# Norms as products with a diagonal matrix, squares taken from PSUM, and modulation products moved into the MLP

### What is the reference?

```python
def rmsnorm(x, g):                       # every norm named below
    return x * rsqrt(mean(x * x, -1) + EPS) * g

def first_block(x, ...):
    proj = rmsnorm(x, g_pre_mix) @ w_in
    o_a, o_b = rmsnorm(attention_a(proj), g_out_a), rmsnorm(attention_b(proj), g_out_b)
    h = x + rmsnorm(concat([o_a, o_b]) @ w_o, g_post_mix)
    a = relu(rmsnorm(h, g_pre_mlp) @ w_up)
    h = h + rmsnorm((a * a) @ w_down, g_post_mlp)
    gate = sigmoid(h @ w_ple_gate + b_ple_gate)
    return h + rmsnorm(gate * (p @ w_ple_proj), g_post_ple)

def second_block(x, c, ctx, c_ctx, ...):
    h_lat, h_ctx = x, ctx
    for layer in range(2):
        shift, scale, gate = split(silu(c) @ w_mod + b_mod, 3)      # one set for latents, one for context
        u = rmsnorm(h, norm[layer]) * (1 + scale) + shift           # for both token sets
        # layer 0: cq, ckv = u @ ...; q = rmsnorm(cq) @ w_uq; kv = rmsnorm(ckv) @ w_ukv; attention, mLSTM
        # layer 1: gated linear attention and neighbourhood attention
        h = h + gate * mixer(u)                                     # the context only in layer 0
    return rmsnorm(h_lat, final_norm)
```

### What does the change do?

A norm no longer writes a scaled copy of its tile. GpSimd makes a 128x128 diagonal matrix of the tile's factors, and the product of the tile with it, on TensorE, transposes and scales at once. Sums of squares are taken by half or by tile, for `post_mix`, `post_mlp`, `cq` and `ckv` straight from PSUM, and factors are made tile by tile. The residual is added as one operation per tile on VectorE, with the gain applied to the halves before the factor is known. Modulation products 1, 2 and 3 move into the MLP, after its 3rd, 5th and 7th `up` product. The third weight slot ends earlier, so the context is loaded and its two tiles are normed between the halves of the last gate product. The norm ahead of layer 1 is interleaved with the end of `out01` and with `gv`, whose order with `gqk` is swapped. The first load is in two parts.

```diff
...
     mods(0, 1)
     for c in range(8):
         fm(f"up{c}", "w_up", c * 512, c * 512 + 512)
-        if c == 0:
-            mods(1, 2)
+        if c in MLP_MODS:
+            mods(MLP_MODS[c], 1)
         if c:
             for h in range(2):
                 one(f"down{c - 1}.{h}", "w_down", 4 * c - 4, 4 * c, h * 512, h * 512 + 512)
...
 PLAIN = [name for name, _ in CHUNKS if name[:3] == "mod" or name in ("uq0", "uq1", "ukv")]
 SPLIT = [name for name, _ in CHUNKS if name not in PLAIN]
 SPLIT_NO = {name: p for p, name in enumerate(SPLIT)}
-FIRST_BLOCK = NUMBER["pg1.1"] + 1
+FIRST_BLOCK = NUMBER["pg0.0"] + 1
...
         self.full_n, self.empty_n = [0] * 8, [0] * 8
         self.uses = {}
         self.gemm, self.turn, self.outp = Ring(0, 1, 2, 7), Ring(4, 5), Ring(6, 7)
-        self.mod_ring, self.up_ring = Ring(2, 6, 3, 6, 3, 6, 3, 6, 6, 6, 6, 3), Ring(4, 5, 6, 7)
+        self.mod_ring, self.up_ring = Ring(2, 3, 6, 3, 6, 6, 6, 6, 3), Ring(4, 5, 6, 7)
         self.w_used = Count(self.sem("weights_used"))
         self.freed = {}
-        self.xn_freed = {}
...
     def col(self, name, j0=0, n=None):
         c0, w = COLS[name]
         return self.cols[:, c0 + j0:c0 + (w if n is None else j0 + n)]
+    def diag(self, name, i):
+        return self.rtmp[:, i, :] if name == "ckv" else self.xn[:, i // 2, 768 + P * (i % 2):768 + P * (i % 2) + P]
     def stat(self, n=1):
         self.stat_at += n
...
             t.wait_ge(*mark)
         nb = min(4, width // P - j0)
         for j in range(nb):
-            m = t.transpose(u.ps[:, j * P:(j + 1) * P], src[:, (j0 + j) * P:(j0 + j + 1) * P], K.ident)
+            o, x = u.ps[:, j * P:(j + 1) * P], src[:, (j0 + j) * P:(j0 + j + 1) * P]
+            m = t.transpose(o, x, K.ident) if diag is None else t.matmul(o, x, diag, start=True, stop=True)
         m.then_inc(K.full[u.b], 1)
         if pair:
             u.n = K.pairs
     return K.full[u.b], u.full
-def te_norm_turn(K, name, n, width, pair=True):
-    for i in range(n):
-        at = SCALED[name] + i
-        ready = [(K.sem("scaled_pool" if i % 2 else "scaled_act"), at // 2 + 1)]
-        K.xn_freed[at] = te_turn(K, (name, i), K.xn[:, i % 2, 0:width], width, ready, pair)
-def te_mods(K, m):
+def te_norm_turn(K, name, srcs, width, pair=True, first=0, stands=lambda i: []):
+    for i, src in enumerate(srcs, first):
+        te_turn(K, (name, i), src, width, stands(i) + [(K.sem("diag"), DIAGS[name] + i + 1)], pair, K.diag(name, i))
+def te_mods(K, m, ring=None):
     t = K.t
-    u = te_bank(K, K.mod_ring.next(), ("mod", m))
+    u = te_bank(K, (ring or K.mod_ring).next(), ("mod", m))
     for kc in range(2):
...
+    te_norm_turn(K, "b", [K.o_tm[:, i, 512:1024] for i in range(2)], 512)
     t.wait_ge(*K.turned(("b", 1, 0)))
     for c in range(2):
         te_fill(wo[c], 8)
     K.note["wo_done"] = K.freed["wo1.1"]
-    for m in (0, 1, 2):
-        te_mods(K, m)
-    te_norm_turn(K, "mlp", 2, D)
+    te_mods(K, 0)
+    te_norm_turn(K, "mlp", [K.H[:, 2, :], K.H[:, 3, :]], D)
...
                                          start=(k + j == 0), stop=(k == KT - 1 and j == 2))
                 m.then_inc(K.full[u.b], 1)
                 K.freed[chunk] = K.full[u.b], u.full
+        if c in MLP_MODS:
+            te_mods(K, MLP_MODS[c], K.up_ring)
         if c:
             sl = (c - 1) % 2
             hid = [x[:, 4 * sl:4 * sl + 4, S:2 * S] for x in K.uT]
                         m.then_inc(*K.w_used.tick())
                         K.freed[chunk] = K.w_used.now()
             K.note["hidden", c - 1] = K.freed[f"down{c - 1}.1"]
-    te_mods(K, 3)
 def te_ple(K):
             m.then_inc(K.full[u.b], 1)
             K.freed["ple"] = K.full[u.b], u.full
     for i in range(2):
-        te_turn(K, ("h", i), K.H[:, 2 + i, :], D, [(K.sem("residual_added_pool" if i == 0 else "residual_added"), 2)])
-    te_tm(K, "pg0", range(2), lambda i: [K.turned(("h", i, 1))])
+        te_turn(K, ("h", i), K.H[:, 2 + i, :], D, [(K.sem("residual_added"), 3 + i)])
+    te_tm(K, "pg0", (2, 3), lambda i: [K.turned(("h", i - 2, 1))])
     te_modulation_columns(K, 0)
-    te_tm(K, "pg1", range(2), lambda i: [])
+    te_tm(K, "pg1", (2, 3), lambda i: [], between=lambda: te_norm_turn(K, "um0", [K.H[:, i, :] for i in range(2)], D))
...
     t = K.t
-    te_norm_turn(K, "um0", 4, D)
     of_tile = lambda i: [K.turned(("um0", i, 1))]
-    te_tm(K, "cq", range(4), of_tile, n=Q_RANK)
+    ctx, lat = (te_tm_steps(K, "cq", tiles, of_tile, n=Q_RANK) for tiles in ((0, 1), (2, 3)))
+    te_fill(ctx, 2 * 4 + 4)
+    te_norm_turn(K, "um0", [K.H[:, 2, :]], D, first=2)
+    te_fill(ctx, 4)
+    te_norm_turn(K, "um0", [K.H[:, 3, :]], D, first=3)
+    te_fill(lat, 16)
     te_tm(K, "ckv", range(4), of_tile, n=KV_RANK + ROPE + 16)
     te_mods(K, 4)
-    te_norm_turn(K, "cq", 4, Q_RANK, pair=False)
-    te_norm_turn(K, "ckv", 4, KV_RANK, pair=False)
+    te_norm_turn(K, "cq", [K.cq_tm[:, i, :] for i in range(4)], Q_RANK, pair=False, stands=lambda i: [K.taken_out(("cq", i))])
+    te_norm_turn(K, "ckv", [K.ckv_tm[:, i, :] for i in range(4)], KV_RANK, pair=False, stands=lambda i: [K.taken_out(("ckv", i))])
     for i in range(4):
         for c, n in enumerate((512, 256)):
...
         te_fill(out[0], 2 if i < 3 else 0)
     te_fill(out[0], 16)
     te_modulation_columns(K, 1)
-    te_fill(out[1], 32)
+    te_fill(out[1], 4 * 4 + 3 * 4)
+    te_norm_turn(K, "um1", [K.H[:, 0, :]], D)
+    te_fill(out[1], 4)
+    te_norm_turn(K, "um1", [K.H[:, 1, :]], D, first=1)
...
-    te_norm_turn(K, "um1", 4, D)
-    all_u = lambda _: [K.turned(("um1", 3, 1))]
+    all_u = lambda _: []
+    gv = te_tm_steps(K, "gv", range(4), lambda i: [K.turned(("um1", i, 1))])
+    for i in (2, 3):
+        te_fill(gv, 4)
+        te_norm_turn(K, "um1", [K.H[:, i, :]], D, first=i)
+    te_fill(gv, 32)
     te_project(K, "gqk.0", (0, 1), all_u, lambda ft, w, kk, k: (S, [x[:, k, ft * P:(ft + 1) * P] for x in w], [x[:, kk, S:2 * S] for x in K.uT]))
     te_project(K, "gqk.1", (2, 3), all_u, lambda ft, w, kk, k: (512, [x[:, k, (ft - 2) * P:(ft - 1) * P] for x in w], [x[:, kk, :] for x in K.uT]))
     te_modulation_gates(K, 1, (1,))
-    te_tm(K, "gv", range(4), all_u)
     te_project(K, "ga", (0,), all_u, lambda _, w, kk, k: (512, [x[:, k, :] for x in w], [x[:, kk, :] for x in K.uT]))
     t.wait_ge(K.sem("wgate_in"), 16)
     t.wait_ge(*K.taken_out(("ga", 0)))
...
-def ac_squares(K, name, srcs, width, ready, junk=None):
-    a, ss = K.a, K.ss[name][0]
+def ac_square(K, name, n, src, width, ready, junk=None):
+    a, ss, w = K.a, K.ss[name][0], src.shape[-1]
     j = K.probs[:, 0:2, :].rearrange("p a b -> p (a b)") if junk is None else junk
-    for i, src in enumerate(srcs):
-        for mark in ready[i]:
-            a.wait_ge(*mark)
-        if K.squares.n:
-            a.wait_ge(*K.squares.now())
-        a.activation(j[:, 0:width], src, ACT.Square, accum_out=ss[:, i:i + 1]).then_inc(*K.squares.tick())
-    K.note["squares", name] = K.squares.now()
-def ac_scale(K, name, i, src, width):
-    a, at = K.a, SCALED[name] + i
-    a.wait_ge(K.sem("rstd"), NORMS[name] + 1)
-    if at >= 2:
-        a.wait_ge(*K.xn_freed[at - 2])
-    a.activation(K.xn[:, i % 2, 0:width], src, ACT.Copy, scale=K.ss[name][1][:, i:i + 1]).then_inc(K.sem("scaled_act"), 1)
+    for mark in ready:
+        a.wait_ge(*mark)
+    if K.squares.n:
+        a.wait_ge(*K.squares.now())
+    a.activation(j[:, 0:w], src, ACT.Square, scale=width ** -0.5, accum_out=ss[:, n:n + 1]).then_inc(*K.squares.tick())
+    K.note["square", name, n] = K.squares.now()
...
+    for i in range(2):
+        ac_square(K, "b", i, o_b[i], 512, [K.taken_out(("B", "o", 2 * i + 1))])
+    ac_norm_turn(K, "b", 1, [x[:, 4:8, :] for x in K.uT], dead)
     ac_after(K, "wo0.0")
     ac_after(K, "wo1.0")
+    for c in range(2):
+        for i in range(2):
+            ac_square(K, "post_mix", 2 * i + c, K.uses[(f"wo{c}", i)].ps, D, [K.stands((f"wo{c}", i))])
+        if c == 0:
+            ac_after(K, "wo0.1")
     for i in range(2):
-        ac_copy(K, ("wo0", i), half(K.mix[:, i, :], 0))
-    ac_after(K, "wo0.1")
+        ac_square(K, "mlp", i, lat[i], D, [(K.sem("residual_added"), 1 + i)])
     ac_after(K, "wo1.1")
-    ac_squares(K, "post_mix", [K.mix[:, i, :] for i in range(2)], D, [[K.taken_out(("wo0", i)), K.taken_out(("wo1", i))] for i in range(2)])
-    ac_squares(K, "mlp", lat, D, [[(K.sem("residual_added_pool"), 1)], [(K.sem("residual_added"), 1)]])
-    ac_norm_turn(K, "mlp", lat, D, K.uT, [0, P], [K.note["wo_done"]])
+    ac_norm_turn(K, "mlp", 2, K.uT, [K.note["wo_done"]])
...
     a = K.a
+    a.dma_start(K.pf, K.ins["pT"].rearrange("(k p) t -> p k t", p=P)).then_inc(K.sem("pT_in"), 16)
     for c in range(9):
         if c < 8:
             for kc in range(2):
                     a.wait_ge(*K.note["hidden", c - 2])
                 k0 = 4 * (c % 2) + 2 * kc
```

(252 more changed lines are left out.)

119 lines of the change are left out of this document (54 added, 65 removed).

### Where does the old version spend its time?

One profiled execution on the slowest core, in us unless ns is written; L12 is line 12 of the kernel. 1 busy time (PEld: TensorE's weight loads), 2 busy tenths in 40 slices (PEclk: granted clock), 3 DMA queues, 4 the chain that ended last, 5 costly groups with the idle time before them and its releaser, 6 DMA issues.

```text
span 1202.1 us, 14742 instructions
## 1 busy us (share of the span) xinstructions
PE 1009.4 (84%) x6042; PEld 821.6 (68%) x6042; DVE 551.8 (46%) x845; ACT 431.1 (36%) x694; POOL 202.4 (17%) x242
## 2 busy tenths in 40 slices
PE   3998758999997839877999788798895988898986
PEld 3886647989985629535788656567674868676865
DVE  3655433444445452215536544535445133655653
ACT  4445332443443454315531132321326135212442
POOL 3500023100101140120010101002214000740001
PEclk8999977999998869988999989999886888999988
DMA  8632155555556122123014434123323131123040
GB/s 302 218 115 92 33 196 177 181 198 182 186 199 227 62 77 71 40 70 105 1 37 158 140 106 141 39 102 105 106 71 107 53 105 57 35 66 125 1 140 35
DMA packets 83782, 134.09 MB, mean 112 GB/s; under 512 B 4841, under 2 KB 42651, under 8 KB 83460
## 3 DMA queue, kind: packets, MB, share of 16 engines
q1 hardware_dynamic: 79520, 120.54, 30.6%
q0 software_dynamic: 3184, 8.08, 2.0%
q10 hardware_dynamic: 1012, 4.53, 1.1%
HBM read 132.04 MB, written 1.10 MB: 111 GB/s over the span
## 4 chain that ended last, share of the span: by engine, by line
PE 70%; DVE 10%; ACT 8%; issue 5%; POOL 4%; DMA 4%; ACTq 0%; POOLq 0%; DVEq 0%
PE banks L508 28%; PE banks L672 8%; PE banks L770 8%; PE banks L789 7%; PE banks L659 4%; PE banks L551 4%; PE banks L640 3%; ACT w_hi L1121 3%; DVE w_lo L1590 3%; PE banks L647 2%; PE banks L612 1%; DMA wraw<-in_l_w_mod 1%; PE banks L585 1%; POOL arena L2420 1%; DVE arena L1999 1%
## 5 line engine op out<-in xcount | busy, mean ns | idle before, releaser
L1590 DVE TENSOR_TENSOR w_lo<-wraw,w_hi 128x2048 fp32r<-128x2048 f32 (+3 forms) x73 | 167.8, 2300 | 251.2 <-ACT w_hi L1121 251.2
L1121 ACT CAST w_hi<-wraw 128x2048 fp32r<-128x2048 f32 (+3 forms) x73 | 135.5, 1858 | 210.3 <-PE banks L508 123.2
L508 PE MATMUL banks<-w_hi,uT_hi 128*128 128x512 f32 (+2 forms) x400 | 160.4, 401 | 10.3 <-DVE w_lo L1590 5.8
L508 PE MATMUL banks<-w_lo,uT_hi 128*128 128x512 f32 (+2 forms) x400 | 156.5, 391 | 0.0
L508 PE MATMUL banks<-w_hi,uT_lo 128*128 128x512 f32 (+2 forms) x400 | 156.3, 391 | 0.0
L508 PE MATMUL banks<-uT_hi,w_hi 128*128 128x256 f32 (+1 forms) x264 | 95.6, 362 | 22.6 <-DVE arena L2152 7.0
L508 PEld LDWEIGHTS banks<-w_hi,uT_hi 128*128 128x128 f32 x400 | 78.7, 197 | 25.7 <-issue 12.4
L508 PE MATMUL banks<-uT_lo,w_hi 128*128 128x256 f32 (+1 forms) x264 | 91.6, 347 | 0.0
L508 PE MATMUL banks<-uT_hi,w_lo 128*128 128x256 f32 (+1 forms) x264 | 91.4, 346 | 0.0
L508 PEld LDWEIGHTS banks<-w_hi,uT_lo 128*128 128x128 f32 x400 | 78.4, 196 | 14.8
L508 PEld LDWEIGHTS banks<-w_lo,uT_hi 128*128 128x128 f32 x400 | 79.0, 197 | 13.2
(11 more groups left out here) (257 smaller groups left out, 1950.6 us busy)
## 6 DMA issues: line engine op xcount, KB each, us to landing
wraw<-in_l_w_in SPq DMA_DIRECT2D x26, 1024.0 KB, 5.2
wraw<-in_l_w_mod SPq DMA_DIRECT2D x21, 1024.0 KB, 5.2
wraw<-in_w_up SPq DMA_DIRECT2D x11, 1024.0 KB, 5.3
wraw<-in_w_down SPq DMA_DIRECT2D x11, 1024.0 KB, 5.0
wraw<-in_l_w_out SPq DMA_DIRECT2D x8, 1024.0 KB, 5.0
wraw<-in_w_in SPq DMA_DIRECT2D x6, 1024.0 KB, 7.6
H<-in_w_up SPq DMA_DIRECT2D x5, 1024.0 KB, 5.3
H<-in_w_down SPq DMA_DIRECT2D x5, 1024.0 KB, 5.1
```

What stands on the lines that cost most here:

```text
L508: m = t.matmul(u.ps[:, 0:n], l[x], r[y], start=(kc + k + j == 0), stop=(kc == kparts - 1 and k == kn - 1 and j == 2))
L1121: a.copy(K.halves(name)[0], K.raw(name)).then_inc(K.sem("weights_hi"), 1)
L1590: v.tensor_tensor(lo, K.raw(name), hi.bitcast(F32), ALU.subtract).then_inc(K.sem("weights_lo"), 1)
```

### How long did it take before?

| | |
|---|---|
| time, median of three | 1201.92 us |
| the profiled execution | 1203.38 us, its span 1202.1 us |
| TensorE (PE) busy | 1009.4 us, 84% of the span |
| VectorE (DVE), ScalarE (ACT), GpSimd (POOL) busy | 551.8, 431.1, 202.4 us |
| chain that ended last | PE 70%, DVE 10%, ACT 8%, issue 5%, POOL 4%, DMA 4% |
| idle of PE before the transposes of the norms (L585) that ends with the scaling on ACT (L1154) | 41.4 us |
| idle of PE before the modulation products (L612) that ends with their weights' transfers | 19.8 us and 4.7 us |
| granted clock, mean | 0.91 |

### What did the forecast say?

The kernel was taken as bound by TensorE inside stages and short serial chains between them. Terms 21 - 6 + 12 + 17 + 15 + 8 = 67 us, less 11, left 56: 1146 us, range 1128 to 1172.

### Did it help?

Change in run time: -1.6%.

The kernel takes 1183.34 us (median; 1182.2 to 1186.65), where the kernel before, measured beside it, takes 1203.01 us. The ratio is 0.9839, with a 95% interval of 0.9812 to 0.9866: about 19.7 us faster, and outside the range of the prediction, which ended at 1172 us. The profiled execution took 1186.65 us, the longest of the four, and its span is 1185.3 us.

What follows compares the result with a forecast made beforehand.

Steps and rivals of the forecast that it cites:

- the MLP's term: In the MLP: three modulation products of 1.93 us return, 6 us in all; DMA share 0.53 leaves room for their transfers.
- a way to the other side: MLP products hold two of three slots, 8 us three times; context's norm waits, 10 more; about 1222 us; slower 0.03.
- The front of the MLP: Behind the attention: two modulation products and their transfers leave the stage, about 21 us less.
- The end of the MLP: Around the gate's start: product 3 gone and the residual shorter, 12 us less.
- Ahead of `cq`: At the norm of four tiles: the context is normed early, 17 of 26 us go.
- only the latents' chain stays: Ahead of cq: with the context normed early, only the latents' chain remains, so 17 of 26 us go.
- Ahead of layer 1: At the norm ahead of layer 1: hidden behind gv, 15 of 22 us go.
- a product with a diagonal costs what a transpose does: On TensorE, at the norms: a product with a diagonal costs about what a transpose does, 0.11 us each.
- The 8 us from small places: First load, norms of cq and ckv and last norm: some 8 us together, estimated from similar idle time.
- The 11 us set aside for waits that turn up elsewhere: No stage named: 11 us taken off the sum of 67 us for waits appearing elsewhere, leaving 56.

### Why was the prediction wrong, point by point?

The prediction was 1146 us, 1128 to 1172, and the changed kernel took 1183.34 us; the direction was right, the size was not. It added 21 us at the front of the MLP, 12 at its end, 17 ahead of `cq`, 15 ahead of layer 1 and 8 elsewhere, took 6 off for three modulation products in the MLP, and 11 for unknown waits.

The main cause of the measured outcome is the MLP's term. The step that failed was that the MLP's DMA share of 0.53 leaves room for the added transfers, so that the products cost their own 6 us. The MLP went from 182 to 216.5 us, 34.6 us more, against some 50 us gained in the other stages. The share was no measure of the room. What runs out is the three landing slots. An unsplit modulation chunk holds its slot until TensorE uses it; two in a row hold two slots, and the next three chunks go one after the other through the third, at 9.3 us and more each (1.9 us on ScalarE, 2.3 on VectorE, 5 to 6 of transfer), where TensorE uses one in 5.5 to 5.8 us. With the same products and bytes but the two halves of each modulation product apart, the MLP took 192.9 us and the kernel 1160.18 us, 23.2 us less. With only one of the three products in the MLP it took 191.6 us.

Holding explains the first two of the three chunks only. TensorE had used both modulation chunks by 222.5 us, and still the third chunk, of `up`, was loaded into the same slot at 233.22 us, with two slots free, because the kernel fixes each chunk's slot and the order of the loads beforehand. Of the 21 us that TensorE stood idle in the MLP, 12.9 us were waits for `down` chunks and 8.1 us waits for that third chunk. This division is read from the trace; no run tries the two parts apart.

The move of products 1 to 3 alone, made in the kernel before, gave an MLP of 212.7 us and a time of 1231.84 us, 27.9 us slower than before; some 7.5 us of that is a wait ahead of the product with `p`, which the whole change avoids by loading `p` earlier. The rest of the change is worth 48.5 us on top of that kernel. In the changed kernel the move of two products costs 4.5 us in the end: with products 1 and 2 put back in front of the MLP the kernel took 1178.82 us.

The prediction named this as a way to the other side: two of three slots held, 8 us three times. That was the right mechanism, but it counted only in a case with other losses, in which the kernel would be slower than before, at 3 in 100. It belonged in the sum: the measured price is 28.8 us beyond the products' own 6, 9.6 us each.

Of the 34.6 us, 21 are idle time, about 5.8 the three products, and the rest, some 7.5 us, is a slower TensorE: from 175 to 391 us it is busy 195.05 us at a granted clock of 0.95, where before, from 191 to 373 us, it was busy 181.71 us at 0.98. The clock moves between two levels, 1.2 and 2.4 GHz, and TensorE was idle before each stretch at the lower one: read in steps of 2 us it was at 0.50 from 233 to 237 us behind 4.75 us of idle time, from 301 to 303 behind 2.38 us, and from 355 to 361 behind 4.00 us. With the halves apart the clock is 0.99 and TensorE is busy 188.33 us.

The front of the MLP was forecast to give 21 us, by shorter norms and two modulation products less, and gave 15.2 (31.2 to 16.0 us); the 16 diagonal products there ran at half clock, 3.79 us. Neither part gives this alone. With the new norms but two of the products put back the front was 35.5 us, with one wait of 14.2 us for a transfer; with the products moved but the old norm it was 27 us. So the place was right and the term too large, and the gain comes only when both the transfers and the scaled copies are gone from the front.

The end of the MLP was forecast to give 12 us, by the absence of product 3 and a shorter residual, and gave 13.5 (27.2 to 13.7). The size was right. The residual had no part in it: in both chains the way leads from the last `down` product over the products with `p` and not over the residual. What went is the wait for product 3's chunk (5.90 us of transfer behind a split of 4.2) and its own 1.93 us. It took the early load of `p` too, which the prediction did not name: with the move alone the end was 27.7 us.

Ahead of `cq` the forecast was 17 us, from hiding the context's norm; from the first gate product to the end of `ckv` it gave 3.4 (84.5 to 81.1). The step that failed was that only the latents' chain stays. ScalarE and VectorE work in the order of their programs, and the context's two tiles, 5 us each, stood in front of the latents' gate. On TensorE the context's diagonal products stood in front of the last gate products, which ended at 441.1 us, where they ended at 431.1 with the context's norm put behind the gate. That is the wait in TensorE's order, 10 us, that the prediction named as part of its way to the other side. The work was moved and not hidden: with the context's norm behind the gate the kernel took 1184.16 us, the same. TensorE, meant to work on the context meanwhile, waited 5.49 us for the context's factors and 5.63 us for a split of `cq`. The shares of these waits are read from the traces and were not tried one by one.

Ahead of layer 1 the forecast was 15 us and the measured gain is 16 (from 0.2 us ahead to 16.1). There the products that fill the time, `gv` on the tiles already normed, were ready: the stretch has PE busy 21.47 of 25 us at full clock. In the programs no gate of another tile stands behind this norm on ScalarE and VectorE, as it does ahead of `cq`; that this makes the difference was not tried.

That a product with a diagonal costs what a transpose does held: 16 of them took 1.80 us at full clock, 0.11 us each, as two transposes took 0.22 us before.

The 8 us from small places did not come. The norms of `cq` and `ckv` gave 2.5. The start gave nothing: the first product came 3.4 us earlier (19.27 against 22.65 us), but the attention's projections ended 1.7 us later (103.10 against 101.38). The 3.4 us were gone behind two slow splits on VectorE, told in the last section; where the further 1.7 us come from was not followed. The 11 us set aside for waits that turn up elsewhere stood for no stage, and they hid part of the error.

### What carries over to other kernels?

Room for added loads isn't read from the DMA share but from the slots: write down in which slot each chunk lands and how long it is held, and count what is left for the others. A chunk that is used straight from its slot is held longest, and two of them in a row are far worse than two apart. Where slots and load order are fixed beforehand, look also for a load that waits for its own slot while another is free. Work placed "early" only hides if it uses idle time of every in-order engine it runs on, TensorE among them; ask for each engine what stands behind it, and whether the product that is to fill the gap has its weights.

### What did the runs show of the hardware that was not expected?

A split on VectorE (`w_lo`, a two-input operation on 128x2048) takes 2.29 us, but around 30 to 44 us it took up to 8.85, beside long operations of GpSimd on the bias table. From the timeline after (start us, us), VectorE first and GpSimd below:

```profile
...
29.22 6.29 DVE L1619 TENSOR_TENSOR w_lo<-H,w_hi 128x2048 fp32r<-128x2048 f32 x1 [7.80 <-ACT w_hi L1140]
35.44 8.85 DVE L1619 TENSOR_TENSOR w_lo<-wraw,w_hi 128x2048 fp32r<-128x2048 f32 x1
...
```

```profile
...
27.13 7.97 POOL L2337 TENSOR_SCALAR arena<-arena 128x3072 f32<-128x3072 f32 x1 [9.45 <-DMA arena<-in_bias_t]
35.08 7.07 POOL L2339 TENSOR_TENSOR arena<-probsT,arena 128x3072 f32<-128x3072 f32 x1
...
```

The second split ends at 44.29 us, 2.14 us after GpSimd's operation, about its own length: as if it had begun only then. Before the change the same pair ended at 44.23 and 42.08 us. GpSimd's operations start with the landing of the bias table, at 27 us in both kernels, and so the 3.4 us gained at the first product were gone by 44 us (44.29 against 44.23). The Trainium skill, "SBUF — State Buffer", section "Who interferes with whom", says that a VectorE instruction with two inputs in SBUF contends with a GpSimd instruction that reads SBUF. The same page of the Trainium skill, section "Summary: rules for kernel authors", says that the one of the two that is issued second is blocked until the first has finished. The trace agrees for the second split. For the first it does only in part: it was slowed, to 6.29 us, but ended 0.41 us after GpSimd's operation, less than its own length. That this sharing took the start's gain is read from the two traces and was not tried by a run.
